# Moving steps of the input blocks and key splits between units of a decoder layer's schedule

## The diff under test

Block 2 and block 4 of x take their steps one to two units later; the splits numbered 1, 4 and 5 move by one or two units; the fold of block 3 stays at `U_GB`, where split 4 stood ahead of it on VectorE. Block 1 of x is asked for after chunk 6, not 5, the core's own x after chunk 8, not 6, the constants after chunk 10, not 5. There are 22 warming products for 16. The taps are dealt out anew over the steps (their number stays 248), the second transpose of the probabilities and its copies move by one unit, and the copies into `qblk` move from `U_GB` to `U_GB + 1`.

```diff
--- before.py
+++ after.py
@@ -126,23 +126,23 @@
 
 
 
-SPLIT_AT = {U_Q + 2: [0], U_Q + 3: [1], U_K0: [2], U_K0 + 1: [3], U_GB: [4], U_GB + 1: [5], U_GB + 7: [6], U_K1 + 2: [7],
+SPLIT_AT = {U_Q + 2: [0], U_Q + 4: [1], U_K0: [2], U_K0 + 1: [3], U_GB + 2: [4], U_GB + 3: [5], U_GB + 7: [6], U_K1 + 2: [7],
             U_V1 + 3: [8], U_K2: [9], U_K2 + 1: [10], U_K2 + 3: [11]}
-X_SQUARE = {6: 1, U_Q + 1: 2, U_V0 + 2: 3, U_GB + 2: 4}
-X_FOLD = {7: 1, U_Q + 2: 2, U_GB: 3, U_GB + 3: 4}
-X_MEAN = {9: 1, U_Q + 4: 2, U_GB + 2: 3, U_GB + 5: 4}
-X_RSQRT = {10: 1, U_Q + 5: 2, U_GB + 3: 3, U_GB + 7: 4}
-X_NORM = {9: (0, 0), 10: (0, 1), 12: (1, 0), 13: (1, 1), U_Q + 5: (2, 0), U_K0: (2, 1), U_GB + 4: (3, 0), U_GB + 5: (3, 1),
-          U_K1: (4, 0), U_K1 + 1: (4, 1)}
-X_HI = {11: 0, 14: 1, U_K0 + 1: 2, U_GB + 6: 3, U_K1 + 2: 4}
-X_LO = {11: 0, 15: 1, U_K0 + 1: 2, U_GB + 6: 3, U_K1 + 2: 4}
+X_SQUARE = {6: 1, U_Q + 2: 2, U_V0 + 2: 3, U_GB + 3: 4}
+X_FOLD = {7: 1, U_Q + 3: 2, U_GB: 3, U_GB + 7: 4}
+X_MEAN = {9: 1, U_Q + 5: 2, U_GB + 2: 3, U_K1: 4}
+X_RSQRT = {10: 1, U_K0: 2, U_GB + 3: 3, U_K1 + 1: 4}
+X_NORM = {9: (0, 0), 10: (0, 1), 12: (1, 0), 13: (1, 1), U_K0: (2, 0), U_K0 + 1: (2, 1), U_GB + 4: (3, 0), U_GB + 5: (3, 1),
+          U_K1 + 1: (4, 0), U_K1 + 2: (4, 1)}
+X_HI = {11: 0, 14: 1, U_V0: 2, U_GB + 6: 3, U_K1 + 3: 4}
+X_LO = {11: 0, 15: 1, U_V0: 2, U_GB + 6: 3, U_K1 + 3: 4}
 
 TAP_ORDER = [(k, tau) for half in range(2) for tau in range(CW) for k in range(4 * half, 4 * half + 4)]
 
 
 def taps_in(s):
 
-    for to, n in ((KT, 0), (12, 4), (U_Q, 2), (U_K0, 1), (U_V0, 4), (U_GB, 5), (U_K1, 1), (U_V1, 7), (U_K2, 8)):
+    for to, n in ((KT, 0), (12, 3), (U_Q, 1), (U_K0, 1), (U_V0, 3), (U_GB, 5), (U_K1, 1), (U_V1, 7), (U_K2, 8), (U_V2, 10)):
         if s < to:
             return n
     return 8
@@ -373,12 +373,12 @@
 
         for n in range(4, NCHUNK):
             load_chunk(n)
-            if n == 5:
+            if n == 10:
                 for t, name in ((headmean, "headmean"), (ident, "ident"), (qkw, "qkw")):
                     sp.dma_start(t[:, :], a[name]).then_inc(s_qkw, 16)
+            if n == 8:
+                sp.dma_start(xres[:, :, :], a["x0"]).then_inc(s_res, 16)
             if n == 6:
-                sp.dma_start(xres[:, :, :], a["x0"]).then_inc(s_res, 16)
-            if n == 5:
                 load_x(1)
             if n == 12:
                 load_x(2)
@@ -647,7 +647,7 @@
 
 
         pe.wait_ge(s_warm, 1)
-        for _i in range(16):
+        for _i in range(22):
             T.matmul(ps[:, 5, 0:P], conv[:, 0, 0:P], conv[:, 1, 0:P], start=True, stop=True)
         for u in range(NU):
             kind, i, chunks = UNITS[u]
@@ -675,7 +675,7 @@
                 scores(1)
             if u == U_GA + 4:
                 turn_probs(0)
-            if u == U_GA + 6:
+            if u == U_GA + 7:
                 turn_probs(1)
             if u == U_CO:
                 sample_scores()
@@ -853,7 +853,7 @@
             if s == U_CO + 2:
                 act.wait_ge(s_smax, 1)
                 A.activation(prow[:, :], prow[:, :], ACT.Exp, bias=ssum[0:DS * NH, 1:2], scale=SCALE, accum_out=ssum[0:DS * NH, 2:3]).then_inc(s_sP, 1)
-            if s in (U_GA + 5, U_GA + 7):
+            if s in (U_GA + 5, U_CO):
                 pair = 0 if s == U_GA + 5 else 1
                 act.wait_ge(s_PT, pair + 1)
                 A.copy(pt[:, 12 * pair + 4:12 * pair + 12, :], ps[:, 5:7, :].rearrange("p b (x q) -> p (b x) q", q=P)).then_inc(s_pta, 1)
@@ -1086,7 +1086,7 @@
             for _i in range(n - n // 2):
                 tap(taps_done)
                 taps_done += 1
-            if s == U_GB:
+            if s == U_GB + 1:
                 dve.wait_ge(s_qblk0, 1)
                 dve.drain()
                 for hh in range(2):
```

## What the kernel has to compute

```
xn = rms_norm(x, norm_mix_w)
z  = xn @ w_in           # q, k, v (3 groups x 4 heads x 64), GLU value ua and gate ub, gates ga, gb
q, k = rms_norm(q), rms_norm(k)                         # per head
A = merge(window_attention(q, k, v) for (window, dilation) in ((128,1), (512,4), (2048,16))) @ w_att
u = ua * sigmoid(ub)
B = silu(layer_norm(causal_dwconv(u, conv_w, 31) + conv_b)) @ w_conv_out
x = x + (sigmoid(ga) * A + sigmoid(gb) * B) @ w_out
x = x + swiglu(rms_norm(x, norm_ffn_w))                 # 1024 -> 2816 -> 1024
```

## The kernel as it stood

| | |
|---|---|
| runs, us | 382.18, 393.07, 395.01 (median 393.07) |
| profiled execution, us | 383.61 |
| its span on the slowest core (core 1), us | 381.8, mean granted TensorE clock 0.982 |
| spans of all cores, us | 375.3 to 381.8 |
| the shortest span, core 0, us | 375.3, clock 1.000 |
| busy on core 1, us | TensorE 367.4 (96%), VectorE 191.4 (50%), ScalarE 108.1 (28%) |
| TensorE waited longest for, us | a fold of x (`xsq`) 4.9 in 2 waits, first weights 3.5, start 1.2, `qT` 1.0 |
| chain that ended last | TensorE 86% of the span, DMA 7%, ScalarE 2%, VectorE 2% |

### Profiler output for the unedited kernel

How to read it: one execution, slowest core, us unless ns; L and a number is a source line. 1 busy time by engine, 2 the same in 40 slices (tenths; PEclk the granted TensorE clock), 3 DMA queues, 4 the chain that set the end, 5 groups by cost and what they waited for, 6 DMA issues and landing times.

```text
span 381.8 us, 7537 instructions; the slowest of 8 cores (375.3 to 381.8 us)
## 1 busy us (share of the span) xinstructions
PE 367.4 (96%) x3056; PEld 354.1 (93%) x3056; DVE 191.4 (50%) x547; ACT 108.1 (28%) x214; POOL 1.8 (0%) x11
## 2 busy tenths in 40 slices
PE   5999998995999999999999999999999999999997
PEld 5999997995999999999979798999999999999997
DVE  1329879847889997879762231543222222210000
ACT  2323295625444234331168131113000000000000
POOL 0000000000000000000000000000000000000000
PEclk9899998996999999999999999999999999999999
DMA  7999999766794054030099965688888888888950
GB/s 176 317 337 342 324 318 317 256 196 198 189 297 161 3 190 152 13 120 3 0 232 336 333 222 164 209 254 291 290 293 302 288 285 294 282 253 286 306 165 14
DMA packets 24265, 86.00 MB, mean 225 GB/s; under 512 B 2948, under 2 KB 5124, under 8 KB 23832
## 3 DMA queue, kind: packets, MB, share of 16 engines
q1 hardware_dynamic: 23944, 84.87, 68.2%
q10 hardware_dynamic: 288, 0.66, 0.8%
HBM read 83.92 MB, written 7.08 MB: 238 GB/s over the span
## 4 chain that ended last, share of the span: by engine, by line
PE 86%; DMA 7%; ACT 2%; DVE 2%; DVEq 1%; issue 1%; SPq 0%
PE ps L526 53%; DMA raw<-weights 7%; PE ps L479 4%; PE ps L481 4%; PE ps L480 4%; PE ps L496 4%; PE ps L498 4%; PE ps L497 4%; PE ps L456 2%; PE ps L554 1%; PE ps L574 1%; PE ps L446 1%; DVE wlo L891 1%; DVE ht L1032 1%; ACT whi L706 1%; DVEq L899 1%
## 5 line engine op out<-in xcount | busy, mean ns | idle before, releaser
L526 PE MATMUL ps<-nx,raw 128*128 128x132 f32 x704 | 79.5, 276 | 0.0
L526 PEld LDWEIGHTS ps<-nx,raw 128*128 128x128 f32 x704 | 79.4, 190 | 0.0
L957 DVE SCALAR_TENSOR_TENSOR conv<-ubuf,vec,conv 128x128 f32<-128x128 f32 x240 | 71.1, 347 | 4.9 <-issue 0.5
L526 PE MATMUL ps<-xn,raw 128*128 128x132 f32 x352 | 45.6, 290 | 1.0 <-DVE qT L942 1.0
L526 PEld LDWEIGHTS ps<-xn,raw 128*128 128x128 f32 x352 | 44.3, 203 | 2.3 <-DVE qT L942 1.4
L526 PE MATMUL ps<-xw,raw 128*128 128x162 f32 x256 | 37.3, 308 | 3.5 <-DMA raw<-weights 3.5
L526 PEld LDWEIGHTS ps<-xw,raw 128*128 128x128 f32 x256 | 36.7, 194 | 3.8 <-DMA raw<-weights 3.7
L526 PE MATMUL ps<-ax,raw 128*128 128x132 f32 x352 | 39.8, 276 | 0.0
L526 PEld LDWEIGHTS ps<-ax,raw 128*128 128x128 f32 x352 | 39.7, 190 | 0.0
L479 PE MATMUL ps<-whi,xhi 128*128 128x256 f32 (+1 forms) x120 | 34.7, 289 | 0.0
L481 PE MATMUL ps<-whi,xlo 128*128 128x256 f32 (+1 forms) x120 | 33.6, 280 | 0.0
(11 more groups left out here) (177 smaller groups left out, 450.2 us busy)
## 6 DMA issues: line engine op xcount, KB each, us to landing
raw<-weights SPq DMA_DIRECT2D x127, 512.0 KB, 5.4
kvs<-cache SPq DMA_DIRECT2D x7, 584.0 KB, 6.5
xs<-x SPq DMA_DIRECT2D x4, 896.0 KB, 10.9
raw<-weights SPq DMA_DIRECT2D x8, 384.0 KB, 4.6
kcT<-kcT SPq DMA_DIRECT2D x1, 1152.0 KB, 12.2
vc<-vc SPq DMA_DIRECT2D x1, 1152.0 KB, 15.5
kvs<-cache SPq DMA_DIRECT2D x1, 1016.0 KB, 9.3
xg<-xg ACTq DMA_DIRECT2D x2, 324.0 KB, 7.4
```

Source lines behind the costliest of these rows:

```text
L526: mm = T.matmul(bank(u), raw[n % NRAW][:, o:o + P], x[:, k, :], start=k == 0, stop=k == nk - 1)
L957: V.scalar_tensor_tensor(dst, src, w, dst, ALU.mult, ALU.add)
```

## On the chip

Faster: a run takes 0.93% less time than it did.

The changed kernel is a little faster: the ratio to the kernel before is 0.9907, with a 95% interval of 0.9881 to 0.9934. Its executions take 378.12 to 380.05 us against 381.69 to 382.23 before (in some executions of most kernels here one or two pairs of cores show a lower granted clock and the time is 10 us or more longer; these are left out of all comparisons). The forecast was 373 us, a gain of 10.3 us; about 3.6 us came. The profiled execution took 380.05 us, its slowest core, core 4, has a span of 378.3 us at a mean granted clock of 0.991, and the cores lie between 372.6 and 378.3 us.

A forecast was written before the change was run, and what follows sets the result against it. TensorE was taken to bound the kernel, busy for 96% of the span; gains of 4.2 + 2.3 + 2.3 + 1.5 = 10.3 us were to bring 383.6 us to about 373, with a range of 367 to 382.

The forecast's parts named there:

- the places that were priced: Three TensorE waits with slow matmuls: gb units (4.2 and 2.3 us), last q unit (2.3 us), start (1.5 us).
- most of that wait goes: gb units: TensorE's 4.21 us wait for VectorE's fold of x block 3, behind key split 4's low part, mostly goes.
- The 2.3 us of slow matmuls behind it: gb units: 48 matmuls after the wait take 7.90 us against 5.56 before it; 2.3 us return if the clock holds.
- The sum of 10.3 us: Whole kernel: 4.2 + 2.3 + 2.3 + 1.5 us gained, from 383.6 to about 373 us.
- The way to a slower kernel: Group 1's second key unit waits for block 3's low part: two 5 us waits, near 389 us; chance of slower 0.04.
- The start, 1.5 us: Start: 44 warming matmuls leave about 1.5 of 3.49 us weight wait; first 16 matmuls need 2.2 us for 3.70.
- The last q unit, 2.3 us: Last q unit: the 1.01 us qT wait and slow rate of 16 matmuls (3.11 us against 1.85) go, 2.3 us.
- The later asked loads: Loads asked for later in the kernel: they have slack and bring no gain themselves.

## Review

### Why the prediction was wrong

The direction was right and the size was not: 10.3 us were forecast, a ratio of 0.972, and 0.9907 (0.9881 to 0.9934) was measured, about 3.6 us. **The main cause: the change took away one wait and TensorE met the next one in the same chain of side work.** After its first key unit of group 1 it waits 3.0 us, on every core, for VectorE's fold of x block 4 (the adding up of the block's squares, from which TensorE makes the mean). The stage of these keys grew from 16.2 to 21.3 us and gave back the 4.7 us that the `gb` units had gained. With that wait alone avoided, by asking for the mean of block 4 one unit later, the ratio is 0.983 (0.9809 to 0.9851), about 6.5 us; with the fold one step earlier on VectorE the stage takes 16.7 us.

The wait is the largest loss against the forecast, but not the whole of it. By stage lengths, as medians of the eight cores, the places that were priced came short by 3.7 us: `gb` gave 4.7 of 6.5, the q units 1.4 of 2.3, the start 0.5 of 1.5. Another 1.6 us came where none was forecast.

Point by point:

- *"After the change the fold is ahead of the split, so most of that wait goes."* Right. A split parts a chunk of key weights into a high and a low part, and VectorE did one ahead of its fold of x block 3. TensorE waited 4.21 us for that fold on the profiled core; after the change it waits 1.25 us on the slowest core and under 1.3 us on all. With the two splits alone moved, the wait was gone on all eight cores. What is left comes from block 3's own data, which landed at 80.5 us on the slowest core, with square and fold behind it; over the cores the square started at a median of 79.4 us, and at 79.5 before, so the data came no earlier.
- *The 2.3 us of slow matmuls behind it return.* Right for that place on the core that was priced: core 1's `gb` stage fell from 22.3 to 15.3 us, 7.0 us for the 4.2 and 2.3 priced. The median core gained 4.7 us, since the waits before ran from 2.3 to 4.2 us.
- *The sum of 10.3 us.* This is the step that failed. It priced only the waits that the change removes, and took each moved step of block 4 as free. Block 4's fold went four units later, to the end of the `gb` units, so it came behind split 5, block 3's norm, high and low part, and split 6, and TensorE's mean, three units later, was put directly behind the first key unit. The term that was put at nothing measured 5.1 us in the keys: 3.0 us of wait, 0.65 us for the mean itself, which had stood in the `gb` units, and slow matmuls behind it on five of the eight cores. In the kernel before this place cost nothing: with block 4's steps alone moved there, the ratio was 1.0011 (0.9991 to 1.003) and the wait 0.36 us, while TensorE had lost 3.7 us to the earlier wait. Leaving block 4 where it was would not have saved the forecast either: with its steps put back in the changed kernel the ratio was 0.9913 (0.9882 to 0.9943), and the wait of 2.7 us stood in the `gb` units.
- *All prices were read on core 1, the slowest.* That core's span did fall by 9.0 us between the two profiled executions, from 381.8 to 372.8. But the time is that of the slowest of eight cores, and core 4 now took 378.3 us, with 22.5 us in the keys.
- *The way to a slower kernel: block 2's later low part delays block 3, and the second key unit of group 1 waits for block 3's low part.* That wait did not come, and block 3 came no later, as said above. A wait came at the same unit, but for block 4's fold, which stands behind that low part and one more split, and it only cancelled the gain of the `gb` units.
- *The start, 1.5 us: with more warming products the first 16 matmuls run at the later rate.* On the slowest cores they took 2.48 us for 3.70, but six of the eight cores had taken 2.8 us or less before, and the `ub`/`ua` stage only shortened from 38.8 to 38.3 us. The forecast took the loss of the one core whose weights landed last.
- *The last q unit, 2.3 us: a wait of 1.01 us for `qT`, and 3.11 us of slow matmuls behind it.* 1.4 us of the stage came. Four of the eight cores had run these matmuls in 2.07 us before, which is about what the changed kernel takes. The waits named were nearly gone (0.23 us), but ScalarE's work on the chunk of key split 0 still began at a median of 54.5 us, with the DMA engines busy all the time, and TensorE waits for ScalarE behind it, 2.25 us on the slowest core. An earlier arrival at a transfer that is not earlier is no gain.
- *The later asked loads bring nothing themselves.* Not tried alone, and neither were the longer warming, the steps of block 2 or the new order of the taps. The two splits alone gave a ratio of 0.9957 (0.9937 to 0.9976).
- Not foreseen: 0.8 us in the values of group 0, where up to 1.0 us of wait for the low part of a split is gone, and 0.8 us in `ga`, where a wait of 0.6 us for the copies of the probabilities is gone.

The Trainium skill's *Perfetto Trace Analysis*, section Optimization Strategy, advises to find the gaps on the engine that matters and the instruction that will release each. The traces here agree: the gap of 4.21 us closed when its releaser moved ahead. The next question is then: which instruction of the same releaser comes next, and how far behind is it? The trace of the kernel before has the lengths for it: splits 4 and 5, the folds, block 3's norm and low part are 1.2 to 2.3 us each, on an engine that was already busy for 9.07 of 10 us from 90 to 100 us on the slowest core.

### What to carry to other kernels

When engines with fixed program orders feed one another, a wait that is removed hands the time to the next dependency in the chain: before counting it as gain, follow the releasing engine's order forward and see by how much each later product of it beats its reader. Move the reader to the last place where it is not in the way, and put the work into a gap of its own engine: here one later reader took the ratio from 0.9907 to 0.983, while all the moves of block 4 together had brought nothing (0.9913 without them). Then follow what hangs on the reader: the later mean brought back 1.1 us of wait in the values of group 1. And do not price a schedule by the waits of the slowest core alone; stage lengths on all cores show what is common.

### What the runs showed of the hardware

The same wait did not cost the same everywhere. In the changed kernel all eight cores wait 2.98 to 3.00 us at the same place, and on cores 1, 2 and 6 the stage takes 19.8 us, on cores 0, 3, 5 and 7 it takes 21.3 us and on core 4 22.5 us. The windows show the granted clock behind the wait (busy us of each engine, then the clock, DMA share and GB/s). Core 1:

```profile
100.00:105.00 5.00, 5.00 (x33) 4.84 (x32) 4.85 (x17) 2.25 (x4) 0.00 (x0) 1.00 0.31 54
```

Core 0:

```profile
100.00:105.00 5.00, 5.00 (x24) 5.00 (x24) 4.78 (x17) 0.84 (x2) 0.00 (x0) 0.66 0.06 16
```

And TensorE's matmuls on core 0:

```profile
100.87 0.32 PE L497 MATMUL ps<-xlo,whi 128*128 128x328 f32 x1
101.03 0.43 PE L498 MATMUL ps<-xhi,wlo 128*128 128x328 f32 x1
101.26 0.47 PE L496 MATMUL ps<-xhi,whi 128*128 128x328 f32 x1
...
104.26 0.42 PE L498 MATMUL ps<-xhi,wlo 128*128 128x328 f32 x1
104.52 0.31 PE L496 MATMUL ps<-xhi,whi 128*128 128x328 f32 x1
```

Core 0 began again at 99.76 at full rate and was slow from 101.03 to 104.5, after more than 1 us of work; its stage is 1.5 us longer than on core 1, which did not turn slow at all after the same wait. On core 4, as on cores 5 and 7, the first product behind the wait, the mean, already took 1.11 us, about twice the 0.54 us that it took without a wait when the fold stood one step earlier. So a wait of 3 us in one core's trace has a second price that may or may not be paid. The Trainium skill's *TensorE: Matmul & The Clock Gate*, section What's actually happening, says that the clock has two levels, 2.4 GHz and 1.2 GHz, and the factor of two in the mean agrees with it; the 0.66 is then a mean of both over the stretch.
